# Two-layer attention and recurrent backbone: the first pair's columns start earlier in the modulation, its last stores are waited for one stage later, and slots are zeroed from 74 rows

## The chip, the cores and the metric

The kernel runs on one core of a Trainium2 chip. The metric is the device time of one execution in microseconds (us). "PE" is TensorE, "PEld" its weight loads, "DVE" VectorE, "ACT" ScalarE, "POOL" GpSimd, "SP" SyncE, which here only issues DMAs. TensorE's clock has two levels, 1.2 and 2.4 GHz; the profile writes the granted one as 0.50 and 1.00.

## The reference, cut to what matters

There are two layers: neighbourhood attention with a mixture of experts, then a recurrent block with a mixture of experts. Every norm is modulated by vectors that come from one large product. The change touches only the start of layer 0:

```python
mod_l = split(silu(c)     @ ada_w[i] + ada_b[i], 6)     # ada_w[i]: 1024 x 6144, i = 0, 1
mod_c = split(silu(c_ctx) @ ada_w[i] + ada_b[i], 6)
hl = rmsnorm(xl, norm_g[i, 0]) * (1 + sc1) + sh1        # 1024 latent rows of 1024
hc = rmsnorm(xc, norm_g[i, 0]) * (1 + csc1) + csh1      # 256 context rows
q, k, v = (hl @ w_qkv + b_qkv) ...                      # 16 heads of 64
```

and one detail of the experts: their output rows are gathered from a table in memory that has to be zero where no expert wrote. All arithmetic is float32.

## The kernel before, in words

**Stages.** The program is a row of stages, each a block in which all engines run their own instruction streams. A stage ends with a barrier of all engines. The first stage is `modulation`, the second `attention`; projection, experts and layer 1 follow.

**The modulation stage** does three things at once. First, `ada_w` (48 MiB) is streamed in 6 groups `g` of 8 blocks `k`, each 128 rows by 2048 columns, 1 MiB. A block has one of eight buffers (`aw`; five of them lie in the memory of `OT`), so the load of (g, k) waits until PE has used (g-1, k) (semaphore `a_used`). PE multiplies each block by the two condition vectors (4 matmuls of 2x512, `L454`). After the last block of a group DVE adds the bias (4 additions, `L399`) and POOL stores the result to `mod_d` (`L258`). Group 0 holds shift and scale of layer 0; after it PE spreads them over all partitions (`L471`), and DVE and ACT make `g_rows` and `sh_rows`.

Second, the ten row tiles of x and ctx (128 rows of 1024) are normed. Per pair of tiles, called columns `c` = 0 to 4 here (256 rows): DVE takes the squares (`L335`, `squares`), ACT the root (`L283`, `root_`), DVE scales and shifts (`L346`, `L349`, `norm`), PE transposes (`L443`, `turn`, 8 per tile), ACT copies the result to `hT` (`L287`, `evac`). Tiles 0 to 3 come by SP, tiles 4 to 9 by POOL's queue, as the four buffers `xt` come free.

Third, for these columns PE makes V, K and Q of the first pair of heads out of `hT` and three weight tiles `slab` (8 matmuls of 128x256 each, `L430`) and turns V back (`L423`). These are the "pieces".

**The order on PE** is a table: after block `STEPS[c]` stand the two turns of columns c; after the next block V, after the one behind it K, after the third T (the turning of V) and Q. V waits for both `hT` copies of its columns (`ev_ok`).

**The order on DVE**: after the bias of group g come the columns in `AFTER[g]`: `{0: (0, 1), 1: (2,), 2: (3,), 3: (4,)}`, squares of both tiles first, then their norms. The bias addition of group g waits for all 8 blocks of g.

**The order on ACT** stands in these lines, and the roots of the *next* columns are ahead of the copies of these:

```python
for c in range(NT // 2):
    for n in (2 * c, 2 * c + 1):
        if n + 2 < NT:
            root_(n + 2)        # waits for the squares of tile n + 2
    for n in (2 * c, 2 * c + 1):
        evac(n)
    ...                         # then the pieces of c
```

**The attention stage.** While PE works on pair h it makes the projections of pair h + 1. SP loads the slabs and the bias table of pair h when their last use is over, and behind them stores zeros to one eighth of `ys_d`, 592 rows of 4 KB (`L577`, `clear_slots`). The last two of the eight stores stand at the end, and SP waits for all eight before the barrier.

Of the kernel before, what the change touches and what calls it, by code (L numbers as in the profile page):

```python
# [15 lines left out]
D = 1024  # L16
KD = D // P
# [9 lines left out]
PAIRS = HEADS // 2  # L27
# [10 lines left out]
SLOTS = ITEMS * STRIP  # L38
# [48 lines left out]
def program(nc, A, out):  # L87
    root = ExitStack()
    with root:
# [6 lines left out]
        def sem(name):  # L96
            taken.append(sems.enter_context(nc.semaphore(name)))
            return taken[-1]

        def gather_sem(name):  # L100

            return root.enter_context(nc.semaphore(name))
# [38 lines left out]
        def by_columns(rows_ap, n):  # L141
# [6 lines left out]
        LOCAL = 3 * P  # L148
        PIECE = 2 * P
        AFTER = {0: (0, 1), 1: (2,), 2: (3,), 3: (4,)}  # L150
        STEPS = ((1, 4), (2, 3), (3, 2), (4, 1), (5, 0))
        FIRST = [(g, k + i, what, c) for c, (g, k) in enumerate(STEPS)
                 for what, i in (("V", 1), ("K", 2), ("T", 3), ("Q", 3))]
        NHB, NXB = 3, 4
        LOAD_X, LOAD_SLAB = {(1, 0): 2, (1, 1): 3}, {(1, 2): 2, (1, 3): 1, (1, 4): 0}

        def first_pair(stack):

            slab = [sbuf(stack, f"slab{m}", [P, KD, P]) for m in range(3)]
            qT, kT, VT = (sbuf(stack, x, [P, N]) for x in ("qT0", "kT0", "VT"))  # L160
            V, bq = sbuf(stack, "V0", [P, NT, P]), sbuf(stack, "bq", [P, 3, PAIRS])
            sl_in = [sem(f"sl_in{m}") for m in range(3)]
            mask = sbuf(stack, "mask", [P, 2, LOCAL])
            return slab, qT, kT, VT, V, bq, mask, sl_in, sem("w_ps"), sem("w_used")

        def slab_of(h, m):

            return A["qkv_s"][h, :, m].rearrange("o p k c -> (o p) k c")

        def modulation(hT, first, room):  # L170
            slab, qT, kT, VT, V, bq, mask, sl_in, w_ps, w_used = first
            with ExitStack() as st:
                cond = sbuf(st, "cond", [P, 2, KD])
                th = sbuf(st, "th", [P, 2, KD])
# [14 lines left out]
                ab_in, bq_in, bq_ok = [gather_sem(f"ab_in{j}") for j in range(2)], sem("bq_in"), sem("bq_ok")  # L189
                w_in = [sem(f"ada_in{k}") for k in range(KD)]  # L190
                a_used = sem("ada_used")
                m_ready, m_out = sem("mod_ready"), [gather_sem(f"mod_out{j}") for j in range(2)]
                k_id, k_done, k_io, k_cst = sem("k_id"), sem("k_done"), sem("k_io"), sem("k_cst")
                ng_in, rows_ps, gain_ok, sh_ok = sem("b_ng"), sem("b_rows"), sem("b_gain"), sem("b_shift")
                x_in, x_in2 = [sem(f"b_x{j}") for j in range(NXB)], [gather_sem(f"b_more{j}") for j in range(NXB)]
# [5 lines left out]
                with nc.Block() as block:  # L201
                    @block.sync
                    def _(sp):
                        def load_x(n):
                            src = by_columns(A["x"][0], n)
                            sp.dma_start(xt[n][:, :], src).then_inc(x_in[n], 16)

                        sp.dma_start(cond[:, 0, :], A["c"].rearrange("o (k p) -> p (o k)", p=P)).then_inc(c_in, 16)
                        sp.dma_start(cond[:, 1, :], A["c_ctx"].rearrange("(k p) -> p k", p=P)).then_inc(c_in, 16)
                        sp.dma_start(ng, row_to_all(A["norm_g"][0, 0, :], D)).then_inc(ng_in, 16)  # L210
                        load_x(0)
                        load_x(1)
                        for g in range(NG):
                            l, c0 = g // (NG // 2), g % (NG // 2) * GC
                            for k in range(KD):
                                if g:
                                    sp.wait_ge(a_used, (g - 1) * KD + k + 1)
                                sp.dma_start(aw[k], A["ada_w"][l, k * P:(k + 1) * P, c0:c0 + GC]).then_inc(w_in[k], 16)
                                if (g, k) in LOAD_X:
                                    load_x(LOAD_X[g, k])  # L220
                                if (g, k) in LOAD_SLAB:
                                    q = LOAD_SLAB[g, k]
                                    sp.dma_start(slab[q][:, :, :], slab_of(slice(0, 1), q)).then_inc(sl_in[q], 16)

                    @block.gpsimd
                    def _(g):
                        g.memset(ones[:, :], 1.0).then_inc(k_id, 1)
                        g.memset(epst[:, :], EPS).then_inc(k_id, 1)
                        g.memset(ident[:, :], 0.0).then_inc(k_id, 1)
                        g.wait_ge(k_id, 3)  # L230
                        g.affine_select(out=ident[:, :], in_=ident[:, :], compare_op=ALU.not_equal, fill=1.0,
                                        base=0, pattern=[[-1, P]], channel_multiplier=1).then_inc(k_done, 1)

                        g.affine_select(out=ltri[:, :], in_=ones[:, :], compare_op=ALU.is_gt, fill=0.0,
                                        base=0, pattern=[[1, P]], channel_multiplier=-1).then_inc(k_done, 1)
                        for q in range(4):
                            g.wait_ge(k_done, q + 2)
                            g.memset(qcol[32 * q:32 * q + 32, :], float(q)).then_inc(k_done, 1)
                        g.wait_ge(k_done, 6)
                        g.iota(csi[:, 0:EPG], pattern=[[-1, EPG]], base=EPG, channel_multiplier=0).then_inc(k_io, 1)  # L240
                        g.iota(csi[:, C_IOT:C_IOT + ITEMS], pattern=[[1, ITEMS]], base=0, channel_multiplier=0).then_inc(k_io, 1)
                        g.iota(csi[:, C_TOK:C_TOK + NT], pattern=[[P, NT]], base=0, channel_multiplier=1).then_inc(k_io, 1)

                        for o in range(2):
                            g.iota(csi[:, C_PERM + o:C_PERM + EXPERTS:2], pattern=[[-1 if o else 1, EPG], [2 * EPG, 2]],
                                   base=o * (2 * EPG - 1), channel_multiplier=0).then_inc(k_io, 1)
                        g.iota(csi[:, C_K31:C_ALL], pattern=[[-1, EXPERTS]], base=EXPERTS - 1, channel_multiplier=0).then_inc(k_io, 1)

                        def load_bias(n):
                            for j in range(QT):  # L250
                                row = abv[j, 0, n, :]
                                both = bass.AP(tensor=row.tensor, offset=row.offset, ap=[[0, 2], [1, CW4]])
                                g.dma_start(ab[32 * j:32 * j + 2, n % 2, :], both).then_inc(ab_in[n % 2], 16)

                        def store(n):
                            g.wait_ge(m_ready, QT * (n + 1))
                            for j in range(QT):
                                g.dma_start(mod_d[:, n * GC + j * CW4:n * GC + (j + 1) * CW4],  # L258
                                            mo[n % 2][32 * j:32 * j + 2, :]).then_inc(m_out[n % 2], 16)

                        def load_x(n):
                            src = by_columns(A["x"][0], n) if n < NTL else A["ctx"][0, (n - NTL) * P:(n - NTL + 1) * P, :]
                            g.wait_ge(h_ok, n - NXB + 1)
                            g.dma_start(xt[n % NXB][:, :], src).then_inc(x_in2[n % NXB], 16)

                        load_bias(0)
                        load_bias(1)
                        for n in range(NG):
                            store(n)
                            if n + 2 < NG:  # L270
                                load_bias(n + 2)
                            for c in AFTER.get(n, ()):
                                for x in (2 * c + NXB, 2 * c + NXB + 1):
                                    if x < NT:
                                        load_x(x)
                        for b in range(2):
                            g.wait_ge(m_out[b], 16 * QT * NG // 2)

                    @block.scalar
                    def _(a):  # L280
                        def root_(n):
# [236 lines left out]
            return local_tiles(t) + [NTL, NTL + 1]  # L518

        def attention(hT, OT, first):  # L520
            slab, qT0, kT0, VT, V0, bq, mask, sl_in, w_ps, w_used = first
            with ExitStack() as st:
                qT, kT = [qT0, sbuf(st, "qT1", [P, N])], [kT0, sbuf(st, "kT1", [P, N])]
                V = [V0, sbuf(st, "V1", [P, NT, P])]
# [32 lines left out]
                with nc.Block() as block:  # L557
                    @block.sync
                    def _(sp):
# [12 lines left out]

                        def clear_slots(h):

                            n, rows = SLOTS // PAIRS, 16
                            dst = ys_d[bass.ds(h * n, n), :].rearrange("(i p) d -> p i d", p=rows)
                            sp.dma_start(dst, expand(zero[0:rows, :], (1, n // rows))).then_inc(cl_ok, 16)  # L577

# [9 lines left out]
                    def _(g):  # L588
# [14 lines left out]
                        with g.Fori(1, PAIRS // 2) as i:  # L603
                            for hp in range(2):
                                for j in range(2):
                                    table(2 * i + hp, hp, j, False)

                    @block.scalar
                    def _(a):
# [1259 lines left out]
```

## Time and profile before

| | us |
|---|---|
| median of 3 runs | 3089.7 (3086.47 to 3090.57) |
| the profiled execution | 3091.23 |
| its span, first to last instruction | 3089.5 |
| modulation stage in it | 0 to 183.5 |
| attention stage in it | 183.5 to 902.6 |
| PE busy | 2621.9 (85%) |
| DVE, ACT, POOL busy | 1092.2, 927.2, 419.4 |
| mean granted clock of TensorE | 0.924 |

The share of busy time is a mean over all stages, and PE leads in most of them. The change touches the first 6% of the span, so that part is read by itself: what each engine does in stretches of ten us, what each waits for, and in which order the work of PE, DVE and ACT stands.

### The profile page before, as it was taken

Reading aid. Unit: us, or ns where it says so; the run is one execution under the profiler, and the core shown is the slowest. Engines: PE = TensorE matmul, PEld = TensorE weight load, DVE = VectorE, ACT = ScalarE, POOL = GpSimd, SP = SyncE. Lnnn points to the kernel's source line nnn. Section 1 sums busy time; section 2 is a strip of 40 time slices with the busy share of each in tenths; the row PEclk is TensorE's granted clock in tenths of the full one; section 3 lists DMA queues with packets and bytes.
Section 4 is the critical chain, followed back from the end, with each engine's and each line's share of the span. In section 5 each row is a group of like instructions: output and inputs, shape, how many; then the busy total and the mean of one; then the engine's idle time right before and its main releaser. Section 6 shows DMA issues by size and latency. Waiting matters only on the chain. (4 is left out here: it accounts for less than half of the span.)

```text
span 3089.5 us, 68426 instructions
## 1 busy us (share of the span) xinstructions
PE 2621.9 (85%) x27112; PEld 1748.2 (57%) x27113; DVE 1092.2 (35%) x2328; ACT 927.2 (30%) x2036; POOL 419.4 (14%) x628
## 2 busy tenths in 40 slices
PE   5979899799978959999999259999869599999980
PEld 1557677577744537666666134544425466666650
DVE  3423223233334432222222655646444322222226
ACT  1124344344440003333333224234400033333332
POOL 1110000000001112222222300000011122222223
PEclk7989999899999969999999679999979699999995
DMA  9943213322533367999999641000042589999986
GB/s 330 395 88 58 45 29 51 52 43 41 64 103 104 95 264 284 417 409 405 417 418 407 203 121 41 27 27 27 0 165 95 234 351 412 406 418 417 417 340 226
DMA packets 159241, 652.38 MB, mean 211 GB/s; under 512 B 43056, under 2 KB 57392, under 8 KB 103824
## 3 DMA queue, kind: packets, MB, share of 16 engines
q1 hardware_dynamic: 125760, 544.64, 49.4%
q10 hardware_dynamic: 15408, 55.59, 4.6%
q0 software_dynamic: 17952, 50.55, 4.6%
q8 instruction: 73, 1.20, 0.2%
q14 instruction: 48, 0.39, 0.0%
HBM read 575.65 MB, written 75.07 MB: 211 GB/s over the span
## 5 line engine op out<-in xcount | busy, mean ns | idle before, releaser
L1170 PE MATMUL PS<-wt,xT 128*32 128x256 f32 x13056 | 754.6, 382 | 57.7 <-issue 27.4
L1170 PEld LDWEIGHTS PS<-wt,xT 128*32 128x32 f32 x13056 | 505.3, 111 | 277.2 <-issue 80.5
L1110 ACT ACTIVATE y<-PS 32x256 f32<-32x256 f32 x832 | 311.6, 374 | 303.7 <-PE PS L1185 294.8
L1185 PE MATMUL PS<-wt,hidT 128*32 128x256 f32 x6528 | 395.6, 379 | 3.5 <-ACT y L1110 3.5
L741 PE MATMUL PS<-hT,slab 128*128 128x256 f32 x1680 | 387.9, 384 | 0.5
L1323 DVE STREAM_TRANSPOSE xT<-xg 128x256 f32<-128x256 f32 x210 | 93.5, 445 | 709.7 <-PE PS L1170 689.8
L741 PEld LDWEIGHTS PS<-hT,slab 128*128 128x128 f32 x1680 | 314.4, 192 | 46.0 <-issue 4.8
L1185 PEld LDWEIGHTS PS<-wt,hidT 128*32 128x32 f32 x6528 | 256.2, 110 | 100.7 <-issue 5.3
L1075 POOL DMA_INDIRECT xg<-h_d,ib x216 | 212.3, 983 | 174.8 <-POOL ib L1072 174.8
L1104 ACT ACTIVATE th<-PS 128x128 f32<-128x128 f32 x210 | 58.3, 277 | 530.6 <-PE PS L1170 525.4
L676 DVE TENSOR_REDUCE low<-PS 128x1 f32<-128x256 f32 x160 | 66.1, 421 | 386.7 <-PE PS L722 315.5
L1765 PE MATMUL PS<-uT,wg 128*128 128x512 f32 (+1 forms) x384 | 148.4, 547 | 20.5 <-ACT tr L1592 20.5
L948 PE MATMUL PS<-wo,OT 128*128 128x512 f32 x320 | 142.2, 603 | 20.0 <-DMA wr<-in_moe_w_expert 11.5
L1072 POOL COPY ib<-idx 128x1 int32 (+1 forms) x216 | 39.3, 182 | 852.5 <-DVE xT L1323 708.6
L850 POOL TENSOR_TENSOR xt_p<-xt_p,bg 128x1024 f32<-128x1024 f32 x18 | 42.1, 2345 | 828.7 <-DVE bg L865 659.8
L751 PE MATMUL PS<-ident,prob 128*128 128x128 f32 x672 | 106.9, 285 | 47.6 <-ACT probT L644 28.2
L1754 PE MATMUL PS<-hT,wu 128*128 128x512 f32 (+1 forms) x384 | 140.2, 527 | 8.1 <-DMA wu<-in_lru_w_in 8.1
L948 PE MATMUL PS<-wo,zT 128*128 128x512 f32 x256 | 115.4, 610 | 34.9 <-DMA wo<-in_lru_w_o 29.1
L644 ACT ACTIVATE probT<-PS 128x640 f32<-128x640 f32 (+2 forms) x160 | 98.7, 617 | 139.5 <-PE PS L751 97.0
L1765 PEld LDWEIGHTS PS<-uT,wg 128*128 128x128 f32 x384 | 76.0, 199 | 94.9 <-issue 70.2
L751 PEld LDWEIGHTS PS<-ident,prob 128*128 128x128 f32 x672 | 76.6, 143 | 93.4 <-issue 78.1
L1335 DVE STREAM_TRANSPOSE hidT<-hid 128x128 f32<-128x128 f32 x208 | 64.8, 311 | 169.5 <-PE PS L1185 168.4
(252 smaller groups left out, 2640.5 us busy)
## 6 DMA issues: line engine op xcount, KB each, us to landing
wt<-in_w SPq DMA_DIRECT2D x256, 1024.0 KB
wt<-in_w2s SPq DMA_DIRECT2D x128, 1024.0 KB, 24.1
OT<-in_ada_w SPq DMA_DIRECT2D x30, 1024.0 KB, 19.0
ys_d<-y ACTq DMA_DIRECT2D x52, 512.0 KB, 7.9
ys_d<-zero SPq DMA_DIRECT2D x8, 2368.0 KB, 25.7
aw<-in_ada_w SPq DMA_DIRECT2D x18, 1024.0 KB, 19.9
slab<-in_qkv_s SPq DMA_DIRECT2D x24, 512.0 KB
x_d<-x_p ACTq DMA_DIRECT2D x18, 512.0 KB, 3.4
```

Of the source, the lines that this page charges most:

```text
L644: a.activation(probT[j][:, 0:n], PT[:, 0:n], ACT.Copy).then_inc(pe_ok, 1)
L676: ins = v.tensor_reduce(low[:, j, 0:1], SF[:, c0:c0 + nc_], AX, ALU.min)
L741: mm = pe.matmul(W, slab[m][:, k, :], hT[:, k, c * PIECE:(c + 1) * PIECE], start=(k == 0), stop=(k == KD - 1))
L751: mm = pe.transpose(PT[:, c * P:(c + 1) * P], prob[j][:, c * P:(c + 1) * P], ident[:, :])
L948: mm = t.matmul(PS[:, 2 * (n % 2) + h, :], Z[:, k, n * P:(n + 1) * P], wo[:, k, h * 512:(h + 1) * 512], start=(k == 0), stop=(k == KD - 1))
L1075: g.indirect_dma_start(out=xg[j][:, :], out_offset=None, in_=h2v, in_offset=bass.IndirectOffsetOnAxis(ap=ib[j][:, :], axis=0)).then_inc(g_ ...
L1110: ins = a.activation(buf[STRIP * j:STRIP * (j + 1), g * QD:(g + 1) * QD], PS[32 * g:32 * g + 32, DOWN, 0:QD], ACT.Copy)
L1170: mm = t.matmul(PS[32 * g:32 * g + 32, UP, 0:QD], xT[:, k * 32:k * 32 + 32], wt[b][:, q, c * 1024 + g * QD:c * 1024 + g * QD + QD], start= ...
L1185: mm = t.matmul(PS[32 * g:32 * g + 32, DOWN, 0:QD], hT[:, k * 32:k * 32 + 32], wt[b][:, q, c * 1024 + g * QD:c * 1024 + g * QD + QD], star ...
L1323: v.transpose(xT[:, :], xg[j][:, :]).then_inc(xT_ok, 1)
L1754: mm = t.matmul(dst[:, c:c + wd], w[:, k, o * P:(o + 1) * P], hT[:, k, c:c + wd], start=(k == 0), stop=(k == KD - 1))
L1765: mm = t.matmul(dst[:, c:c + wd], wg[:, q, k, o * P:(o + 1) * P], uT[k][:, c:c + wd], start=(k == 0), stop=(k == 1))
```

## The change

Three edits and one that carries them:

- `STEPS` moves every columns' turns ahead: from after blocks (1,4), (2,3), (3,2), (4,1), (5,0) to after (1,1), (2,0), (2,7), (3,6), (4,5). The pieces follow at the same distance. In `FIRST` their places are now counted through the end of a group. SP's small loads stand elsewhere among the blocks: x tiles 0 and 1 and `norm_g` behind (0,2), (0,4), (0,6) instead of ahead of all; the slabs behind (1,0), (1,1), (1,2), ahead of x tiles 2 and 3, which come behind (1,3) and (1,4).
- POOL's wait for the stores of `mod_d` leaves the end of the modulation and stands at the end of POOL's part of the attention.
- `clear_slots` takes its zeros from 74 partitions, 8 rows each, instead of 16 partitions, 37 rows each.

`AFTER` and the order on DVE and ACT are as before.

```diff
-        STEPS = ((1, 4), (2, 3), (3, 2), (4, 1), (5, 0))
-        FIRST = [(g, k + i, what, c) for c, (g, k) in enumerate(STEPS)
+        STEPS = ((1, 1), (2, 0), (2, 7), (3, 6), (4, 5))
+        FIRST = [((g * KD + k + i) // KD, (g * KD + k + i) % KD, what, c) for c, (g, k) in enumerate(STEPS)
                  for what, i in (("V", 1), ("K", 2), ("T", 3), ("Q", 3))]
-        LOAD_X, LOAD_SLAB = {(1, 0): 2, (1, 1): 3}, {(1, 2): 2, (1, 3): 1, (1, 4): 0}
+        LOAD_X, LOAD_SLAB = {(0, 2): 0, (0, 4): 1, (1, 3): 2, (1, 4): 3}, {(1, 0): 2, (1, 1): 1, (1, 2): 0}
...
-                        sp.dma_start(ng, row_to_all(A["norm_g"][0, 0, :], D)).then_inc(ng_in, 16)
-                        load_x(0)
-                        load_x(1)
...
+                                if (g, k) == (0, 6):
+                                    sp.dma_start(ng, row_to_all(A["norm_g"][0, 0, :], D)).then_inc(ng_in, 16)
...
-                        for b in range(2):
-                            g.wait_ge(m_out[b], 16 * QT * NG // 2)
-
...
-                            n, rows = SLOTS // PAIRS, 16
+                            n, rows = SLOTS // PAIRS, 74
...
+                        for b in range(2):
+                            g.wait_ge(m_out[b], 16 * QT * NG // 2)
```

What SP issues, before, from its first DMA to the blocks of group 1 (`xt_b0` to `xt_b3` are x tiles 0 to 3, `gt_rows` holds `norm_g`, `OT` and `aw5` to `aw7` are the buffers of the blocks):

```order
L210 DMA gt_rows<-in_norm_g 128x1024
L206 DMA xt_b0<-in_x 128x1x1024
L206 DMA xt_b1<-in_x 128x1x1024
L218 DMA OT<-in_ada_w 128x2048 x5
...
L218 DMA OT<-in_ada_w 128x2048
L206 DMA xt_b2<-in_x 128x1x1024
L218 DMA OT<-in_ada_w 128x2048
L206 DMA xt_b3<-in_x 128x1x1024
L218 DMA OT<-in_ada_w 128x2048
L223 DMA slab2<-in_qkv_s 128x1024
```

And after, from the last block of group 0:

```order
L216 DMA aw7<-in_ada_w 128x2048
L216 DMA OT<-in_ada_w 128x2048
L223 DMA slab2<-in_qkv_s 128x1024
L216 DMA OT<-in_ada_w 128x2048
L223 DMA slab1<-in_qkv_s 128x1024
L216 DMA OT<-in_ada_w 128x2048
L223 DMA slab0<-in_qkv_s 128x1024
L216 DMA OT<-in_ada_w 128x2048
L207 DMA xt_b2<-in_x 128x1x1024
L216 DMA OT<-in_ada_w 128x2048
L207 DMA xt_b3<-in_x 128x1x1024
```

x tile 3 stood behind two blocks of group 1 and one other tile; now it stands behind five blocks, three slabs and one other tile.

PE before, from the spreading of group 0 to the first K (lines 443 are the turns of tiles 0 and 1):

```order
L471 MATMUL PS<-mo0,ident 128x512 x8
L454 MATMUL PS<-OT,csil 2x512 x20
L443 MATMUL PS<-ident,hb_b0 128x128 x8
L443 MATMUL PS<-ident,hb_b1 128x128 x8
L454 MATMUL PS<-aw5,csil 2x512 x4
L430 MATMUL PS<-hT,slab2 128x256 x8
L454 MATMUL PS<-aw6,csil 2x512 x4
L430 MATMUL PS<-hT,slab1 128x256 x8
```

PE after, from the same place up to the turns of tiles 2 and 3:

```order
L468 MATMUL PS<-mo0,ident 128x512 x8
L451 MATMUL PS<-OT,csil 2x512 x8
L440 MATMUL PS<-ident,hb_b0 128x128 x8
L440 MATMUL PS<-ident,hb_b1 128x128 x8
L451 MATMUL PS<-OT,csil 2x512 x4
L427 MATMUL PS<-hT,slab2 128x256 x8
...
L451 MATMUL PS<-aw7,csil 2x512 x4
L451 MATMUL PS<-OT,csil 2x512 x4
L440 MATMUL PS<-ident,hb_b2 128x128 x8
L440 MATMUL PS<-ident,hb_b0 128x128 x8
```

The turns of tiles 0 and 1 now stand behind two blocks of group 1 instead of five, and those of tiles 2 and 3 behind one block of group 2 instead of four. So the turns of columns 1 come one block after the end of group 1, those of columns 2 directly after the end of group 2, and those of columns 3 one block ahead of the end of group 3.

## Rows read from the trace of the kernel before

**Rows 1.** Windows of the modulation's end: busy time of each engine, clock, DMA share, GB/s.

```profile
150.00:160.00 10.00, 9.72 (x72) 5.33 (x64) 2.75 (x4) 2.41 (x3) 2.05 (x4) 1.00 0.82 320
160.00:170.00 10.00, 10.00 (x62) 6.54 (x62) 0.00 (x0) 1.33 (x3) 0.00 (x0) 1.00 0.01 2
```

**Rows 2.** PE in order of time: start, us, line, work, idle before and releaser.

```profile
32.51 1.89 PE L454 MATMUL PS<-aw,csil 128*2 128x512 f32 x8 [0.60 <-DMA aw<-in_ada_w]
62.20 1.89 PE L454 MATMUL PS<-OT,csil 128*2 128x512 f32 x8 [7.58 <-DMA OT<-in_ada_w]
68.61 3.69 PE L430 MATMUL PS<-hT,slab 128*128 128x256 f32 x16 [0.22 <-ACT hT L287]
102.70 1.04 PE L454 MATMUL PS<-aw,csil 128*2 128x512 f32 x8
107.00 1.97 PE L443 MATMUL PS<-ident,hb_b 128*128 128x128 f32 x16
111.48 3.69 PE L430 MATMUL PS<-hT,slab 128*128 128x256 f32 x16 [1.54 <-ACT hT L287]
124.52 1.90 PE L454 MATMUL PS<-aw,csil 128*2 128x512 f32 x16
134.16 5.38 PE L430 MATMUL PS<-hT,slab 128*128 128x256 f32 x16 [3.16 <-ACT hT L287]
148.89 2.76 PE L454 MATMUL PS<-aw,csil 128*2 128x512 f32 x24
152.44 1.97 PE L443 MATMUL PS<-ident,hb_b 128*128 128x128 f32 x16
155.65 3.69 PE L430 MATMUL PS<-hT,slab 128*128 128x256 f32 x16 [0.28 <-ACT hT L287]
169.54 2.76 PE L454 MATMUL PS<-aw,csil 128*2 128x512 f32 x24
```

**Rows 3.** DVE and ACT in order of time, after group 0 and at the end of group 2.

```profile
46.83 1.23 DVE L349 TENSOR_TENSOR hb_b<-hb_b,sh_rows 128x1024 f32<-128x1024 f32 x1
...
103.81 2.84 DVE L399 TENSOR_TENSOR mo<-PS,ab 2x512 f32<-2x512 f32 x4 [13.62 <-PE PS L454]
107.95 1.22 DVE L335 CUSTOM_DVE_ANT_0 gt_rows<-xt_b 128x1024 f32<-128x1024 f32 x1
109.22 0.29 ACT L283 ACTIVATE rt_b<-ss_b,epst 128x1 f32<-128x1 f32 x1 [0.97 <-DVE ss_b L335]
109.42 1.92 ACT L287 ACTIVATE hT<-PS 128x1024 f32<-128x1024 f32 x2
```

**Rows 4.** Windows of 1 and 2 us: columns as in rows 1 (last three: clock, DMA share, GB/s).

```profile
52.00:54.00 2.00, 1.26 (x8) 0.11 (x8) 1.30 (x2) 0.00 (x0) 0.46 (x1) 0.50 1.04 279
66.00:68.00 2.00, 2.00 (x16) 1.27 (x15) 1.43 (x2) 1.58 (x2) 0.00 (x0) 0.76 1.03 426
...
136.00:137.00 1.00, 1.00 (x4) 0.82 (x3) 0.96 (x2) 0.00 (x0) 0.00 (x0) 0.50 1.05 424
```

**Rows 5.** The end of the modulation on POOL: its last stores, and the drain ahead of the barrier.

```profile
175.50 2.05 POOL L258 DMA_DIRECT2D mod_d<-mo  x4 [18.61 <-DVE mo L399]
L201 POOLq DRAIN  x1: 4471/4471/4471, 178.9 to 178.9; - x1
```

**Rows 6.** SP in the attention: zeroing, slabs of the next pair, wait, the stage's end.

```profile
190.65 0.37 SPq L577 DMA_DIRECT2D ys_d<-zero  x1
236.69 18.68 SPq L565 DMA_DIRECT2D slab<-in_qkv_s  x2
...
770.10 0.92 SPq L577 DMA_DIRECT2D ys_d<-zero  x2
...
SPq L557 <- DMA ys_d<-zero: 48.4, 1, 48.4
...
L557 SPq EVENT_SEMAPHORE  x1: 17/17/17, 902.6 to 902.6; - x1
```

**Rows 7.** ACT's DMA queue over the whole span: packets, MB, share of 16 engines.

```profile
q10 hardware_dynamic: 15408, 55.59, 4.6%
```

More of the change, by code:

```diff
@@ L163, in first_pair @@
             mask = sbuf(stack, "mask", [P, 2, LOCAL])
-            return slab, qT, kT, VT, V, bq, mask, sl_in, sem("w_ps"), sem("w_used")
+            m_out = [gather_sem(f"mod_out{j}") for j in range(2)]
+            return slab, qT, kT, VT, V, bq, mask, sl_in, sem("w_ps"), sem("w_used"), m_out
         def slab_of(h, m):
@@ L170, in modulation @@
         def modulation(hT, first, room):
-            slab, qT, kT, VT, V, bq, mask, sl_in, w_ps, w_used = first
+            slab, qT, kT, VT, V, bq, mask, sl_in, w_ps, w_used, m_out = first
             with ExitStack() as st:
@@ L191, in modulation @@
                 a_used = sem("ada_used")
-                m_ready, m_out = sem("mod_ready"), [gather_sem(f"mod_out{j}") for j in range(2)]
+                m_ready = sem("mod_ready")
                 k_id, k_done, k_io, k_cst = sem("k_id"), sem("k_done"), sem("k_io"), sem("k_cst")
@@ L520, in attention @@
         def attention(hT, OT, first):
-            slab, qT0, kT0, VT, V0, bq, mask, sl_in, w_ps, w_used = first
+            slab, qT0, kT0, VT, V0, bq, mask, sl_in, w_ps, w_used, m_out = first
             with ExitStack() as st:
```

## The prediction

> **What bounds the kernel now.** PE leads over the span, but the edits lie in its first 6%, so I read the windows of that stage first [rows 1]. The reader is to see two different limits. Until about 64 us PE waits for blocks of `ada_w`: the block of (1,4) makes it wait 7.58 us [rows 2]. From there on PE is late and hardly waits for DMA again; the last loads land before 160 us, and from 160 to 170 us DMA moves 2 GB/s while PE is busy for the whole 10 us [rows 1]. PE's last product ends at 169.54 + 2.76 = 172.3 us [rows 2]. Behind it only the last bias, the last stores and a drain remain [rows 5]. The end of the stage is therefore set by when PE can begin its long run of pieces, and by the holes in it.
>
> Next I read PE in order of time together with DVE and ACT. Before V of columns 2 PE waits 1.54 us for an `hT` copy, before V of columns 3 3.16 us, before columns 4 0.28 us [rows 2]. The turns were done earlier, so why is the copy late? At 107.95 DVE takes the square of tile 7, at 109.22 ACT takes its root, and only at 109.42 come the two copies of tiles 4 and 5 [rows 3]. In ACT's order the roots of the next columns stand ahead of these copies, and the squares of the next columns stand behind the bias of a whole group. This chain is what the change meets.
>
> **The change part by part.** *Start of columns 0.* The norm of tile 1 is done at 46.83 + 1.23 = 48.1 us [rows 3]. Group 0 ends behind the same bytes as before (x tiles 0, 1 and `norm_g` are still ahead of its last block), so this stays, and PE can turn tiles 0 and 1 by about 49 instead of from 64. But the copies now wait for the square of x tile 3, which has moved behind five blocks and three slabs. I need its landing. A block is 1.05 MB; at the 426 GB/s of plain loads it takes 2.5 us, a slab of half the size 1.25 us. While x tiles come in, the rate is 279 GB/s at a full DMA share [rows 4]; over the 14 us of such windows, with three x tiles in them, this costs each tile some 1.6 us beyond its 1.25 us, so 2.8 us. Test on before: from the last block of group 0 at 32.5 to (1,4) lie five blocks, five x tiles (2 to 6) and two slabs, 12.5 + 14 + 2.5 = 29, so 61.5; the trace has 62.2 [rows 2]. For x tile 3 in the changed order: five blocks, three slabs, x tiles 2 to 5, 12.5 + 3.8 + 11.2 = 27.5, so it lands at **60.0**. From the start of the later square to V it is 111.48 - 107.95 = 3.5 us [rows 2, 3]: V of columns 0 starts at **63.5**, against 68.6. So three blocks of advance on paper are worth 5 us.
>
> *The clock.* PE will have idled from 50 to 63.5. After the 7.58 us of idling that ended at 62.2 the clock was at 0.50 until within the window of 66 to 68 [rows 4], some 4.7 us, so half of that, 2.4 us, is lost. In the step after the 3.16 us hole the clock fell too (0.50 at 136 us, rows 4): it took 148.89 - 134.16 = 14.7 us against 124.52 - 111.48 = 13.0 [rows 2], 1.7 us lost. I take 2.4 after holes of 7 us or more, 1.7 to 2.0 after 4 to 5 us.
>
> *The chain, columns by columns.* V to the end of Q takes 13.0 us and holds three blocks. A further block takes 0.86 us (2.76 for three, the last with its tail). The last block of a group starts 1.1 us ahead of the bias (102.70, 103.81), and V comes 7.7 us behind the start of the bias (103.81, 111.48), if the next squares hang on it [rows 2, 3].
> - Columns 0: V 63.5, Q ends 63.5 + 13.0 + 2.4 = 78.9. Group 1 has (1,5) to (1,7) left: bias at 78.9 + 1.7 + 1.1 = 81.8.
> - Columns 1 need squares 4 and 5, behind that bias: V 81.8 + 7.7 = 89.4 (before 89.7, where nothing held it). Hole 4 us. Q ends 104.2.
> - Columns 2: (2,4) to (2,7), bias at 104.2 + 2.6 + 1.1 = 107.9, V **115.5** (before 111.5). Q ends 130.6.
> - Columns 3: the turns stand behind (3,6), four blocks on, 134.1, but squares 8 and 9 wait for the bias of group 3, whose last block comes behind the turns (+1.9): bias 137.1, V **144.8** (before 134.2). The hole is 7.8 us. Q ends 144.8 + 13.0 + 2.4 = 160.2.
> - Columns 4 need no further root: turns 3.55 us behind Q (148.89, 152.44), V 3.2 us on, 167.0 (before 155.65). Q ends 180.0.
> - Left are (5,1) to (5,7), seven blocks, 6.2 us: **186.3**, against 172.3.
>
> That is **+14.0 us**. The loads don't bind: each block is loaded when its forerunner of eight blocks ago is used, and before they ended ahead of 160 us although PE was late.
>
> *The wait for the stores.* The last stores are issued by 177.6 and the drain begins at 178.9 [rows 5]. Without the wait the drain can begin some 1.1 us earlier: **-1.1**. The 4.5 us of the drain itself I keep; if it only waits for the same stores, the gain is nothing, if it was caused by the wait, 5.6. In the attention POOL's streams end long before the stage does, so the wait costs nothing there.
>
> *The zeroing.* It is on no path now: the stores leave at 190.65, the next slab load at 236.69, and the last two are done 48.4 us into SP's wait, at about 819, while the stage ends at 902.6 [rows 6]. I take **0**; what would end that is rival 3.
>
> Sum: 14.0 - 1.1 = +12.9. The profiled execution took 3091.2, so it would take 3104.1; on the median, 3089.7 + 12.9 = **3102.6 us**.
>
> **Rivals.** *1: the holes don't form, the loads bind.* Were the copies not held by later roots, PE would start its pieces at some 51 us, keep up with the loads, and end just behind them: at full rate (the 150 to 160 window shows 0.82 of a full share) they end at about 155.5. Then 172.3 - 156.5 = 16 us go, with the 1.1: 3072.6. For it speaks that DMA is the floor and PE has the time. Against it speak the orders of ACT and DVE, which are unchanged, and the 1.54 and 3.16 us holes. Chance 0.06.
>
> *2: the holes form but cost less.* If tile 3 lands at 57 and the clock falls in one hole alone, 3.0 and 6.1 us fall away, and with a drain 2 us shorter the sum is +1.8: 3091.5. Rows 4 show the clock falling after both kinds of hole, which speaks against it. Chance 0.13.
>
> *3: the zeroing becomes a path of its own.* One store has 592 packets. From 16 partitions two of them take 48.4 us on 16 engines, 74 packets each, 0.65 us a packet. Stores from 128 partitions take 0.046 x 3089.5 x 16 / 15408 = 0.15 us a packet of 3.6 KB, 0.17 for 4 KB [rows 6, 7]. If 74 partitions spread over all engines, a store gets shorter and nothing changes. If only two engines carry it, each has 296 packets: at 0.17 us 50 us per store, hidden ahead of the slab's use; the last two, issued at 770, end at 770 + 592 x 0.17 = 871, still ahead of 902.6. It decides from 0.22 us a packet on: at 0.25 they end at 918, 15 us late, some 3118. At 0.65 every store takes 192 us, twice a pair's time, and the attention would grow by several hundred us. The 0.17 is the nearer row, as each engine then reads one partition after another with at most one neighbour. Chance 0.14 for a delay, 0.04 of it for the large one.
>
> The Trainium skill, "DMA: Bandwidth & Descriptors", section "Why a DMA increments its semaphore by 16 and not by 1", says that a DMA uses the largest number of engines up to 16 that divides the outermost size of both sides. For 16 partitions that is 16, for 74 it is 2. No row of before has such a shape; by this rule the two-engine case of rival 3 is the one that runs.
>
> **How the numbers follow.** Forecast 0.67, rival 1 0.06, rival 2 0.13, rival 3 0.14. The forecast reaches from 3097 (tile 3 at 57, or the drain gone) to 3109 (each hole at 2.4 us and tile 3 at 62). The range, 3091 to 3119, takes in rival 2 and the small case of rival 3 and leaves out rival 1 and the large case. A measurement of this kernel tells 0.2%, 6.2 us, from no change. Faster by more: rival 1 and a little, 0.07. Within: rival 2 and the low end of the forecast, 0.17. Slower: 0.76.
>
> **What would show it.** In the changed profile PE should wait for an `hT` copy before each V: until about 63.5, then some 4, 5 and 8 us, and not before the fifth; ACT's root should stand directly ahead of each late copy. PE's last product should end near 186, the attention start near 196. If V of columns 0 starts by 55, my landing of tile 3 is wrong. If the store of zeros lands after more than 90 us, or PE waits for a slab, rival 3 holds.

## The result and the profile after

| | before | changed |
|---|---|---|
| median, us | 3089.7 (3086.4 to 3097.24, 9 runs) | 3076.1 (3071.61 to 3084.56, 9 runs) |
| ratio | | 0.9958, 95% interval 0.9944 to 0.9971 |
| span of the profiled execution | 3089.5 | 3070.2 |
| barrier behind the modulation | 183.5 | 196.9 |
| barrier behind the attention | 902.6 | 887.4 |
| modulation, attention, all behind | 183.5, 719.1, 2186.9 | 196.9, 690.4, 2182.9 |

The kernel became 0.42% faster; 3102.6 and slower was forecast. In the profiled executions the modulation lost 13.4 us, the attention won 28.7 and the rest 4.0, together -19.3. (The rest took 2182.9 to 2190.8 us in all the profiles of this study, without order, so no effect can be read from the 4.0. The median moved by 13.6.)

**The modulation went as forecast.** PE of the changed kernel in order of time, the rows that answer to [rows 2]:

```profile
62.87 6.74 PE L427 MATMUL PS<-hT,slab 128*128 128x256 f32 x16 [13.29 <-ACT hT L284]
...
89.45 5.38 PE L427 MATMUL PS<-hT,slab 128*128 128x256 f32 x16 [4.01 <-ACT hT L284]
...
115.54 6.01 PE L427 MATMUL PS<-hT,slab 128*128 128x256 f32 x16 [4.87 <-ACT hT L284]
...
145.12 6.57 PE L427 MATMUL PS<-hT,slab 128*128 128x256 f32 x16 [7.74 <-ACT hT L284]
...
167.81 3.69 PE L427 MATMUL PS<-hT,slab 128*128 128x256 f32 x16 [0.27 <-ACT hT L284]
...
184.28 2.76 PE L451 MATMUL PS<-aw,csil 128*2 128x512 f32 x24
```

Each of these is V of one pair of columns. Before four of them PE waits for the copy into `hT`, and after each long wait V itself takes 5.4 to 6.7 us instead of 3.7, as the clock is at its low level for part of it. In this window, inside the first V, PE is busy throughout and the granted clock (third number from the end) is 0.50:

```profile
64.00:66.00 2.00, 2.00 (x7) 1.53 (x6) 1.96 (x2) 0.00 (x0) 0.15 (x1) 0.50 1.00 414
```

DVE and ACT around the first V, the rows that answer to [rows 3]:

```profile
59.33 1.23 DVE L332 CUSTOM_DVE_ANT_0 gt_rows<-xt_b 128x1024 f32<-128x1024 f32 x1 [8.37 <-DMA xt_b<-in_x]
...
60.60 0.30 ACT L280 ACTIVATE rt_b<-ss_b,epst 128x1 f32<-128x1 f32 x1 [9.30 <-DVE ss_b L332]
60.80 1.92 ACT L284 ACTIVATE hT<-PS 128x1024 f32<-128x1024 f32 x2
```

DVE waits for x tile 3, takes its square, ACT its root, and only then come the copies of tiles 0 and 1, whose turns had ended at 48.6. From 150 to 160 us DMA moves 147 GB/s, where it moved 320 before [rows 1]: the loads now wait longer for PE (SP waits 132.3 us for it in this stage, before 110.2). On POOL only the drain answers to [rows 5]:

```profile
190.23 2.06 POOL L258 DMA_DIRECT2D mod_d<-mo  x4 [12.51 <-DVE mo L396]
...
L202 POOLq DRAIN  x1: 5317/5317/5317, 191.5 to 191.5; - x1
```

**The attention got shorter.** SP issues its stores of zeros once per pair, so the distance from one to the next is the time of a pair:

| from store to store, us | 1 | 2 | 3 | 4 | 5 | 6 | to the barrier |
|---|---|---|---|---|---|---|---|
| before | 92.2 | 89.0 | 110.4 | 89.5 | 109.8 | 88.7 | 132.5 |
| changed | 91.6 | 87.9 | 98.4 | 87.9 | 96.4 | 87.9 | 133.1 |

Distances 3 and 5 hold the turns of the attention's loop (two pairs are one round), and 25.4 of the 28.7 us are gained there. This is the first turn before, ACT and PE merged from the timeline:

```profile
371.75 0.35 SPq L577 DMA_DIRECT2D ys_d<-zero  x1
...
376.15 1.11 PE L751 MATMUL PS<-ident,prob 128*128 128x128 f32 x4 [5.46 <-issue]
...
391.32 0.60 ACT L644 ACTIVATE probT<-PS 128x512 f32<-128x512 f32 x1 [20.12 <-issue]
392.06 1.09 PE L751 MATMUL PS<-ident,prob 128*128 128x128 f32 x4 [12.36 <-ACT probT L644]
```

and the same turn of the changed kernel:

```profile
383.62 0.29 SPq L574 DMA_DIRECT2D ys_d<-zero  x1
...
387.88 1.11 PE L750 MATMUL PS<-ident,prob 128*128 128x128 f32 x4 [5.32 <-issue]
...
392.31 0.60 ACT L643 ACTIVATE probT<-PS 128x512 f32<-128x512 f32 x1 [9.24 <-issue]
393.06 1.09 PE L750 MATMUL PS<-ident,prob 128*128 128x128 f32 x4 [1.63 <-ACT probT L643]
```

The reader is to see that ACT idles 20.1 us with "issue" as the reason: it waits for nothing that the profile shows. PE then waits 12.36 us for ACT. The store of zeros has been issued just before, at 371.75. In the changed kernel the same wait is 9.2 us. Over both turns ACT's row of waits reads, before and changed:

```profile
ACT probT L644 <- issue: 40.9, 2, 20.8
```

```profile
ACT probT L643 <- issue: 18.3, 2, 9.2
```

So ACT waits 22.6 us less, of the 25.4 us that the two turns gain. The other 2.8 us fit the clock, though no run takes them apart: at the first turn PE is busy some 9.5 us at a granted clock of 0.50 before and some 7 us in the changed kernel, which is an estimated 1.2 us per turn. The remaining 3.3 us of the attention lie in the other distances and stay unexplained.

The DMAs of the time in which ACT waits, before:

```profile
q1 hardware_dynamic: 867, 2.70, 96.5%
q8 instruction: 2, 0.03, 0.7%
q14 instruction: 3, 0.02, 0.3%
```

and the changed kernel, from its store to the end of ACT's wait:

```profile
q1 hardware_dynamic: 473, 1.09, 34.6%
q8 instruction: 2, 0.03, 1.6%
q14 instruction: 3, 0.02, 0.7%
```

A few packets of the queues that the profile calls "instruction" are fetched then, in both. Before, SP's queue fills 96.5% of all 16 engines meanwhile.

When these packets come says more than how many there are. Before, from 374 to 389.5 us there is none; in the last 1.8 us of ACT's wait there are two:

```profile
q1 hardware_dynamic: 473, 1.76, 97.3%
```

```profile
q1 hardware_dynamic: 43, 0.18, 90.1%
q8 instruction: 1, 0.02, 3.8%
q14 instruction: 1, 0.01, 1.1%
```

The changed kernel, from 390.5 to 392.3 us, again the last 1.8 us of the wait:

```profile
q1 hardware_dynamic: 19, 0.08, 11.2%
q14 instruction: 1, 0.01, 1.1%
```

The packet of 8 KB on q14 starts 1.6 us before ACT goes on, in both. Its forerunner on q14 started 16.2 us earlier before, and 5.5 us earlier in the changed kernel.

With 74 partitions the store takes fewer engines, as a window of the changed kernel in the middle of a store shows:

```profile
210.00:230.00 20.00, 20.00 (x132) 16.09 (x131) 8.05 (x24) 9.91 (x22) 0.00 (x0) 1.00 0.13 54
```

A DMA share of 0.13 is 2 of 16, and 54 GB/s are 27 per engine, some 0.15 us for a packet of 4 KB. The store takes some 45 us instead of 26.

### The profile page after: what moved, and what is told of

It reads as the page before. It is cut to its first block and busy times, and to the rows that moved or that the text cites. A ratio compares the mean times of both kernels' runs of the same rounds, so it can differ in the third digit from the quotient of the medians.

```text
span 3070.2 us, 68426 instructions
## 1 busy us (share of the span) xinstructions
PE 2621.4 (85%) x27112; PEld 1748.1 (57%) x27113; DVE 1092.5 (36%) x2328; ACT 929.2 (30%) x2036; POOL 420.1 (14%) x628
## 5 line engine op out<-in xcount | busy, mean ns | idle before, releaser
L634 ACT ACTIVATE prob<-PS,low 128x640 f32<-128x640 f32 (+2 forms) x160 | 113.1, 709 | 24.7 <-DVE low L684 22.8
```

What stands on the lines that cost most here:

```text
L634: a.activation(prob[j][:, 0:n], SF[:, o:o + n], ACT.Exp, bias=bias, scale=-1.0, accum_out=sums[:, j:j + 1]).then_inc(ex_ok, 1)
```

## The experiments

**Theory A**: at the turn of the loop ACT has to load instructions, and the zeros, which keep all 16 engines busy, make these loads late. **Rival B**: the other two edits gain it, as the attention starts at another moment. The first run takes the zeroing alone, the second everything but it.

```diff
-                            n, rows = SLOTS // PAIRS, 16
+                            n, rows = SLOTS // PAIRS, 74
```

> The kernel before with the zeroing from 74 partitions and nothing else. Theory A (the stores of zeros from 16 partitions keep all 16 DMA engines busy for 26 us at the turn of the attention's loop, and ScalarE's instructions for the next round are loaded behind them): the attention falls from 719.1 to about 690 us, ScalarE's waits for its instructions at the two turns from 20 us each to about 9, and the time to about 3061. Theory B (the gain comes from the other two edits, for instance since the attention starts at another moment): the attention stays near 719 and the time near 3090.

Measured: 3062.41 us (3055.2 to 3071.63, 6 runs), ratio 0.9908 (0.9889 to 0.9927). The attention takes 691.5 us, ACT's two waits 18.7 us in sum.

The second run is the changed kernel with 16 in that line.

> The changed kernel with the zeroing from 16 partitions as before. Theory A: the modulation's 13.4 us of loss show alone, the attention takes 719 again, some 3103 us. Theory B: it stays at the changed kernel's 3076 or gets faster.

Measured: 3104.29 us (3099.65 to 3110.86, 6 runs), ratio 1.0043 (1.0029 to 1.0058). The modulation ends at 197.5, the attention takes 720.3 us, ACT's two waits 40.7 us. Rival B falls; the zeroing alone carries the gain, and without it the change is 0.43% slower, as the forecast for the rest had it.

Is it the number of engines that counts (**rival C**), or that the store lies at the loop's turn? The third run leaves the store as it was and moves it to the middle of the pair.

```diff
                                     sp.dma_start(slab[m][:, :, :], slab_of(bass.ds(h, 1), m)).then_inc(sl_in[m], 16)
+                                    if m == 2:
+                                        clear_slots(h)
...
                             load_pair(h)
-                            clear_slots(h)
```

> The kernel before; the store of zeros stays on 16 partitions but is issued some 45 us earlier in each pair, behind the slab of V instead of behind the last table, so that it is over when the loop turns. Theory A: the attention takes about 690 us and the time is about 3061, as with 74 partitions, though the store is as slow as before (25.6 us). Rival C (what counts is how many engines the store occupies, wherever it lies): the attention stays near 719.

Measured: 3057.65 us (3054.42 to 3062.57, 4 runs), ratio 0.9897 (0.988 to 0.9914). The attention takes 685.8 us, 33 less than before, with the same slow store:

```profile
ys_d<-zero SPq DMA_DIRECT2D x8, 2368.0 KB, 25.5
```

```profile
ACT probT L645 <- issue: 6.4, 1, 6.4
```

At the other turn ACT waits 6.2 us, which the profile puts down to PE. Rival C falls: where the store lies decides. What is left, some 6 us of waiting at each turn, is there without any store.

The fourth run asks why a packet from 16 partitions took 0.65 us.

```diff
-                            sp.dma_start(dst, expand(zero[0:rows, :], (1, n // rows))).then_inc(cl_ok, 16)
+                            sp.dma_start(dst, expand(zero[0:8 * rows:8, :], (1, n // rows))).then_inc(cl_ok, 16)
```

> The kernel before; the zeros come from 16 partitions that lie 8 apart (0, 8, ... 120) instead of side by side, so the shape and the number of engines stay and only the place of the source changes. If the 0.65 us a packet comes from the crowding of neighbouring partitions, a store takes 6 to 12 us instead of 25.6, the backlog at the loop's turn is short, and under theory A the time is 3060 to 3068. If the packets stay at 0.65 us, nothing changes: 3090.

Measured: 3072.91 us (3069.79 to 3074.08, 4 runs), ratio 0.9938 (0.9922 to 0.9953). The store lands after 14.1 us at 201 GB/s, where neighbouring partitions gave 102 to 106. So the place of the source matters, but I expected 6 to 12 us and a time up to 3068: the store is less than twice as fast. ACT's waits are 25.8 us in sum, between those of the other runs, as theory A has it for a shorter backlog.

The eighth run takes the number of engines to its end.

```diff
-                            n, rows = SLOTS // PAIRS, 74
+                            n, rows = SLOTS // PAIRS, 37
```

> The changed kernel with the zeros taken from 37 partitions, 16 rows each. If the number of engines is the largest one up to 16 that divides the number of partitions, one engine carries all: a store takes 592 x 0.153 = 91 us, DMA share 1/16 = 0.06 and 27 GB/s. The last two then need 181 us behind 754 and end at 935, 48 us behind the attention's end of now, so about 3124 us. If a store spreads over all engines, it takes under 12 us and the time is 3076 or less.

Measured: 3158.78 us, one run. While a store runs, the window reads

```profile
220.00:240.00 20.00, 20.00 (x135) 16.11 (x134) 8.04 (x26) 9.75 (x22) 0.00 (x0) 1.00 0.07 28
```

one engine of 16, as expected. The time is 35 us above what I expected, since I had left out the slabs: part of each now stands behind the zeros.

```profile
PE PS L740 <- DMA slab<-in_qkv_s: 24.9, 5, 7.7
```

So the last two stores are issued at 772.7 instead of 754.3, and they take 196 us instead of 181, to the barrier at 968.7. ACT's two waits are 12.7 us in sum. This is the forecast's rival 3: it does not happen with two engines, and with one it does.

ACT's waits at the two turns, side by side. The last column is the time from one packet on q14 to the next, the one behind which ACT goes on, at the two turns:

| store at the turn | engines, us | ACT's waits | attention | between the packets |
|---|---|---|---|---|
| 16 neighbours (before) | 16, 25.7 | 40.9 | 719.1 | 16.2, 17.4 |
| 16, spread | 16, 14.1 | 25.8 | 700.4 | 9.4, 9.3 |
| 74 (alone) | 2, about 45 | 18.7 | 691.5 | 5.7, 5.5 |
| 37 | 1, about 91 | 12.7 | 773.2 | 2.2, 2.9 |
| 16 neighbours, in mid pair | none at the turn | 6.2 + 6.4 | 685.8 | 2.4, 2.6 |

At each turn of every run the last packet on q14 starts 1.5 to 1.7 us before ACT goes on, and ACT's wait is 3.4 to 3.9 us longer than the last column. So ACT's long wait is a late instruction packet, and it is the store at the turn that makes it late. Two things stay open. No row names the engine whose instructions a packet holds. And the packet does not wait for the whole store: before, it starts at 389.7, while the store lands 25.7 us after 371.75; how much of the store it has to let pass is not shown.

**Theory D**: the holes in the modulation come from ACT's order, roots of the next columns ahead of these columns' copies. **Rival E**: the loads or DVE hold PE there anyway. The fifth run is the changed kernel with the order turned.

```diff
                         for c in range(NT // 2):
                             for n in (2 * c, 2 * c + 1):
-                                if n + 2 < NT:
-                                    root_(n + 2)
+                                evac(n)
                             for n in (2 * c, 2 * c + 1):
-                                evac(n)
+                                if n + 2 < NT:
+                                    root_(n + 2)
```

> The changed kernel; in ScalarE's order of the modulation the copies of columns c stand ahead of the roots of columns c + 1. Theory D (the holes before V are made by that order): PE waits for hT less than 1 us before each V, its last product ends near 158 instead of 187, behind loads that end near 156; the attention starts some 28 us earlier and the time is about 3048. Rival E (the loads or VectorE's chain hold PE there, whatever ScalarE's order): the holes of 4, 5 and 8 us stay and the time is 3076.

Measured: 3052.3 us (3043.93 to 3055.35, 4 runs), ratio 0.9863 (0.9839 to 0.9887). The holes are gone:

```profile
49.31 3.69 PE L427 MATMUL PS<-hT,slab 128*128 128x256 f32 x16 [0.23 <-ACT hT L284]
...
62.67 0.41 PE L420 MATMUL PS<-ident,VT 128*128 128x128 f32 x2 [4.08 <-ACT VT L299]
...
77.70 1.04 PE L451 MATMUL PS<-OT,csil 128*2 128x512 f32 x8 [2.29 <-DMA OT<-in_ada_w]
...
140.78 3.69 PE L427 MATMUL PS<-hT,slab 128*128 128x256 f32 x16 [0.28 <-ACT hT L284]
...
157.26 2.76 PE L451 MATMUL PS<-aw,csil 128*2 128x512 f32 x24
```

The first V starts at 49.3 instead of 62.9, PE waits for blocks again, 2.29 us at 77.70, and its last product ends at 160.0, two us later than I expected. The barrier comes at 169.9, 27 us earlier. The attention behind it took 693.9 us, 3.5 more than in the changed kernel, and the time is 4 us above what I expected; no run shows why. One wait remains, 4.08 us, since the copy of V now stands behind the root of tile 3. Theory D holds.

The sixth run puts the roots behind the pieces as well.

> The changed kernel; ScalarE takes copies, then the pieces' copies, then the roots of the next columns. Theory D: no hole before V; instead the turns wait for their norms some 2 us per columns, as the roots come late. PE's last product near 160, time about 3050, within 4 us of the run with the roots in the middle.

Measured: 3054.14 us (3050.43 to 3056.72, 4 runs), ratio 0.9874 (0.9853 to 0.9895). Barrier at 170.7. The waits of PE's turns for their norms are there, 0.8 to 1.6 us, shorter than expected. The two orders can't be told apart.

The seventh run leaves ACT's order and takes the x tiles forward.

```diff
-        LOAD_X, LOAD_SLAB = {(0, 2): 0, (0, 4): 1, (1, 3): 2, (1, 4): 3}, {(1, 0): 2, (1, 1): 1, (1, 2): 0}
+        LOAD_X, LOAD_SLAB = {(0, 2): 0, (0, 4): 1, (1, 0): 2, (1, 1): 3}, {(1, 2): 2, (1, 3): 1, (1, 4): 0}
```

> The changed kernel; x tiles 2 and 3 come behind blocks (1,0) and (1,1) as in the kernel before, the slabs behind (1,2) to (1,4). If the first V starts late because x tile 3 lands at 59, it now starts at 51 to 53 instead of 62.9 and everything behind it moves up by about 11 us: time about 3065. If other things hold it, 3076. The holes of 4, 5 and 8 us stay in both.

Measured: 3071.04 us (3066.9 to 3074.16, 4 runs), ratio 0.9936 (0.9916 to 0.9955). The first V starts at 51.5, the barrier comes at 188.2, 8.7 us earlier instead of 11, and the time is 6 us above the 3065 that I expected. The second hole shrinks from 4.0 to 2.3 us, the others stay at 4.9 and 7.7. So x tile 3 held the first V. Between the first two V PE now waits 1.53 and 1.45 us for blocks that are not there yet, which is where part of the advance goes.

The ninth run joins what the fifth and the third showed.

> The changed kernel with ScalarE's copies ahead of the roots, and the zeros from 16 partitions again but issued behind V's slab in the middle of each pair. If both mechanisms add, the modulation ends at about 170 as with the copies first, the attention takes about 686 as with the store in mid pair, and the time is some 3045, below both kernels and all runs so far. If the store in mid pair was only good with the old start, it stays at 3052.

Measured: 3044.93 us (3040.82 to 3046.91, 5 runs), ratio 0.9843 (0.9829 to 0.9856), the fastest of all. The modulation ends at 169.1, the attention takes 686.4. The two gains add.

The tenth run moves POOL's wait alone.

> The kernel before with POOL's wait for the stores moved into the attention and nothing else. From the end of POOL's last store issue to the barrier it takes 5.9 us in the kernel before and 4.6 us in the changed one; so 4.6 here, the attention starts 1.3 us earlier, and the time is within 0.2% of before.

Measured: 3092.84 us, one run. POOL's last issue ends at 178.1, the barrier comes at 182.7, so 4.6 us. But the drain grew:

```profile
L202 POOLq DRAIN  x1: 5307/5307/5307, 177.3 to 177.3; - x1
```

It takes 5.3 us instead of the 4.5 of [rows 5], and begins before the last issue has ended. The step from the last issue to the barrier is 1.3 us shorter, in this run and in the changed kernel; the total can't show it.

## Why the prediction was wrong

- **Start of columns 0**: right. Square of tile 3 forecast at 60.0, measured 59.3; V 63.5 and 62.9.
- **The chain**: right. V at 89.4, 115.5, 144.8, 167.0 was forecast, 89.45, 115.54, 145.12, 167.81 measured; the last product ends at 187.0 against 186.3. The modulation's +14.0 came out as +14.7. Runs 5 and 7 show its two causes by taking each away.
- **The clock**: right in size. V after the holes took 3.1, 1.7, 2.3 and 2.9 us longer than 3.7; I had 2.4, 1.7, 2.0 and 2.4.
- **The wait for the stores**: right in sum, -1.1 forecast and -1.3 measured, in part by luck. The drain begins 0.8 us before the last issue has ended, where it began 1.3 us behind it, so 2.1 us earlier; and it takes 0.8 us longer, where I had kept it as it was.
- **The zeroing: wrong.** The failed step is the term **"I take 0", with the ground "It is on no path now"**. I had read who waits for the *data* of the stores and of the slabs behind them, and found nobody. What waits is ACT, for an instruction packet at the loop's turn, and then everything behind it. Measured in its place: -28.7 us of attention in the changed kernel, -27.6 with the zeroing alone. Its sign was not in the forecast either: rival 3 knew the zeroing only as a danger.
- **Two engines**: the reading of the shape was right. Run 1 shows a DMA share of 0.13 for 74 partitions, run 8 0.07 for 37. By the rule cited from the Trainium skill ("DMA: Bandwidth & Descriptors", "Why a DMA increments its semaphore by 16 and not by 1") these are 2 and 1 engines; the trace agrees. The packet took some 0.15 us where I had 0.17, and the last two stores ended some 59 us into SP's wait, far ahead of the barrier. So rival 3's condition came true and its price did not: at two engines neither a slab nor the barrier waits for the zeros.
- **Rival 1** (the loads bind) did not happen: the holes are there. Run 5 comes near its end of PE's work, 160.0 against 156.5, but only once ACT's order was changed, as I had argued.
- **Rival 2** (cheaper holes) did not happen either: x tile 3 came at 59.3 and not at 57, and V was lengthened behind all four holes.

With the zeroing's true size the sum is 14.7 - 1.3 - 28.7 = -15.3, against -13.6 of the medians. The row that told it was in the trace of before: ACT's wait "issue: 40.9, 2, 20.8", two holes of 20 us in the attention. I had set that stage aside: the text ahead of the prediction says that the change touches the first 6% of the span, but its third edit lies in the attention, which ends at 902.6 of 3089.5 us.

## What to carry to other kernels

Ask of every background transfer not only who waits for its data, but what else is fetched while it runs: here, at a loop's turn, instructions. A wait put down to "issue" that is far longer on one engine (20 us) than on another at the same turn (5 us) is a place to look at; try the bulk store elsewhere in the loop, or on few engines. And before work is moved ahead on one engine, look at what stands between on the others: here three blocks of advance cost 14.7 us, and paid only when ScalarE's copies stood ahead of the next columns' roots.

## What the runs showed of the hardware that I had not expected

- With a store of 2.4 MB issued just before the turn of a loop, ScalarE stood idle some 14 us longer per turn (20.1 and 20.8 us in the kernel before, 6.2 and 6.4 in run 3), and the instruction packet behind which it goes on came as much later. Two engines of zeros cost 3 us there (9.2), one almost nothing (6.1 and 6.6).
- The same 16-engine store runs at 102 to 106 GB/s from 16 neighbouring partitions and at 201 GB/s from 16 partitions 8 apart; two engines move 54 GB/s from 74 partitions, one 28 GB/s from 37.
- POOL's drain at a block's end took 4.5 us behind a wait for the last stores and 5.3 us without it.
